# Later scatters behind the first up product, and small operations of a mixture-of-experts kernel in another order

**Trace summary.** One profiled execution on the slowest core, in us unless ns is written; L12 is line 12 of the kernel. 1 busy time (PEld: TensorE's weight loads), 2 busy tenths in 40 slices (PEclk: granted clock), 3 DMA queues, 4 the chain that ended last, 5 costly groups with the idle time before them and its releaser, 6 DMA issues.

```text
span 1350.5 us, 16616 instructions
## 1 busy us (share of the span) xinstructions
PE 1310.3 (97%) x6514; PEld 946.7 (70%) x6514; DVE 779.5 (58%) x780; ACT 682.7 (51%) x764; POOL 16.0 (1%) x23
## 2 busy tenths in 40 slices
PE   9998999999999899999999999999999999999996
PEld 7786788888797778863478873468883468885355
DVE  5555554445678688861188861168871058882026
ACT  6466644443869577730167750167760056771035
POOL 2200000000000000000000000000000000000000
PEclk9999999999999999999999999999999999999999
DMA  9611954343344489999999999999999999999990
GB/s 371 257 63 61 383 187 156 125 156 140 141 188 187 188 320 356 366 362 429 425 429 426 427 391 418 427 425 428 429 426 385 428 425 427 428 429 385 429 378 32
DMA packets 38085, 433.21 MB, mean 321 GB/s; under 512 B 4720, under 2 KB 4720, under 8 KB 6400
## 3 DMA queue, kind: packets, MB, share of 16 engines
q1 hardware_dynamic: 37280, 431.08, 77.5%
q10 hardware_dynamic: 576, 1.11, 0.2%
q0 software_dynamic: 160, 0.03, 0.0%
HBM read 431.15 MB, written 1.05 MB: 320 GB/s over the span
## 4 chain that ended last, share of the span: by engine, by line
PE 81%; DMA 6%; DVE 5%; ACT 5%; issue 2%; SPq 0%; POOL 0%; DVEq 0%; ACTq 0%
PE ps L532 19%; PE ps L522 18%; PE ps L524 18%; PE ps L972 13%; PE ps L984 4%; DMA raw<-in_expert_w 4%; DMA raw<-in_dense_w 3%; DVE w_lo L1611 2%; PE ps L878 1%; PE ps L896 1%; PE ps L942 1%; PE ps L835 1%; PE ps L673 1%; PE ps L621 1%; PE ps L613 1%
## 5 line engine op out<-in xcount | busy, mean ns | idle before, releaser
L1611 DVE TENSOR_TENSOR w_lo<-raw,w_hi 128x2048 fp32r<-128x2048 f32 x169 | 379.9, 2286 | 56.3 <-ACT w_hi L1076 45.3
L1076 ACT ACTIVATE w_hi<-raw 128x2048 fp32r<-128x2048 f32 x171 | 325.5, 1917 | 89.1 <-PE ps L532 79.1
L522 PE MATMUL ps<-w_hi,xh 128*128 128x512 f32 (+1 forms) x848 | 330.0, 391 | 5.0 <-DVE xl L1616 5.0
L524 PE MATMUL ps<-w_hi,xl 128*128 128x512 f32 (+1 forms) x848 | 326.7, 387 | 0.0
L532 PE MATMUL ps<-w_lo,xh 128*128 128x512 f32 (+1 forms) x848 | 219.8, 390 | 5.0 <-DVE w_lo L1611 4.3
L972 PE MATMUL ps<-raw,w_hi_p 128*64 128x512 f32 (+1 forms) x1024 | 196.8, 541 | 0.0
L1599 DVE TENSOR_TENSOR w_lo<-raw,w_hi 128x2048 fp32r<-128x2048 f32 (+1 forms) x66 | 150.2, 2279 | 72.4 <-PE ps L532 52.4
L522 PEld LDWEIGHTS ps<-w_hi,xh 128*128 128x128 f32 x848 | 160.0, 189 | 40.4 <-issue 9.0
L532 PEld LDWEIGHTS ps<-w_lo,xh 128*128 128x128 f32 x848 | 154.9, 188 | 44.8 <-DVE w_lo L1611 11.8
L524 PEld LDWEIGHTS ps<-w_hi,xl 128*128 128x128 f32 x848 | 159.9, 189 | 31.6 <-issue 0.2
L1061 ACT ACTIVATE w_hi<-raw 128x2048 fp32r<-128x2048 f32 (+1 forms) x66 | 124.5, 1894 | 75.3 <-PE ps L532 63.8
(11 more groups left out here) (304 smaller groups left out, 1021.9 us busy)
## 6 DMA issues: line engine op xcount, KB each, us to landing
raw<-in_expert_w SPq DMA_DIRECT2D x160, 2048.0 KB, 16.0
raw<-in_dense_w SPq DMA_DIRECT2D x71, 1024.0 KB, 7.8
raw<-in_expert_w SPq DMA_DIRECT2D x16, 1024.0 KB, 24.3
raw<-in_x_turned SPq DMA_DIRECT2D x2, 512.0 KB, 7.3
res<-in_x SPq DMA_DIRECT2D x2, 512.0 KB, 11.2
raw<-in_dense_w SPq DMA_DIRECT2D x2, 512.0 KB, 4.0
out<-xn SPq DMA_DIRECT2D x4, 256.0 KB, 2.5
region<-in_p_turned ACTq DMA_DIRECT2D x2, 256.0 KB, 6.1
```

Source lines behind the costliest of these rows:

```text
L522: pe.matmul(b, a_hi[:, k, t * P:(t + 1) * P], hi(u, off, w), start=(first and k == 0), stop=False, skip_group_check=True)
L524: pe.matmul(b, a_lo[:, k, t * P:(t + 1) * P], hi(u, off, w), start=False, stop=False, skip_group_check=True)
L1076: act.activation(w_hi[:, (U0 + u) % HI_RING, :], raw[:, s, off:off + UNIT], ACT.Copy).then_inc(hi_done, 1)
L1611: dve.tensor_tensor(w_lo[:, (U0 + u) % LO_RING, :], raw[:, s, off:off + UNIT], w_hi[:, (U0 + u) % HI_RING, :].bitcast(F32), ALU.subtract). ...
```

**Starting point.**

| what | us |
|---|---|
| median of three runs | 1352.42 (1350.79 to 1352.45) |
| the profiled execution's own time | 1352.23 |
| its span | 1350.5 |
| PE busy in the span | 1310.3 (97%) |
| DVE busy | 779.5 (58%) |
| ACT busy | 682.7 (51%) |
| first of the loads of a full item, pair 2 and pair 3, from the span's start | 861.50 and 1071.43 |

**Reference program.**

```python
logits = xt @ w_router
top_vals, top_idx = lax.top_k(logits, 2)
gates = softmax(top_vals)
# per expert block e, of the tokens that chose it:
hb = silu(xb @ w_gate[e]) * (xb @ w_up[e])          # 1024 -> 3584
ys = hb @ w_down[e]                                 # 3584 -> 1024
out = zeros.at[slot_tok].add(ys * slot_gate[:, None])
h = h + out
h = h + sigmoid(rmsnorm(h, ln_ple[1]) @ ple_w_gate[1]) * (p[1] @ ple_w_proj[1])
return rmsnorm(h, ln_final)
```

**Modification.** The scatter of the items before a full item, from the second pair on, goes from the middle of the first gate product to behind the first up product, into banks 4 to 7, and its adds on VectorE go behind the first product of gate and up and one more split. The turning of the selection goes from the first to the second step. In the first full item, the gates of the tokens and the placing of the experts go to the second step, and the second item's number behind that step's remainder. At the end, the last scatter comes after the four w_lo matmuls of the embedding's first product instead of before them; the split of unit 1 comes before the norm's xl; and the second half's squares write their unused output to sig, so that the gain product of the second half no longer waits for them.

```diff
--- before.py
+++ after.py
@@ -193,7 +193,9 @@
     moe_unit_abs = {n: [U0 + u for u in us] for n, us in moe_unit.items()}
     PAIR_STEPS = 2 * WIDE
     post_unit = {"pp": [U0], "pg0": [U0 + 1, U0 + 2], "pg1": [U0 + 3, U0 + 4]}
-    scatter_banks = (2, 6, 3, 7)
+
+
+    scatter_banks, late_scatter_banks = (2, 6, 3, 7), (4, 6, 5, 7)
     gate_banks, embedding_banks = [(4, 5, 6, 7), (2, 3, 6, 7)], [((0, 1), (2, 3)), ((0, 1), (4, 5))]
 
 
@@ -883,7 +885,7 @@
             moe_acc = [[4, 5]]
             dense_hid = TB * FSTEPS
 
-            def scatter(n):
+            def scatter(n, banks=scatter_banks):
 
 
                 pe.wait_ge(y_ready, n)
@@ -893,7 +895,7 @@
                 for t in range(TB):
                     for c in range(2):
                         for y in (y_h, y_l):
-                            mm = pe.matmul(bank(scatter_banks[2 * t + c]), selT[:, t, :], y[:, 4 * c:4 * c + 4, :],
+                            mm = pe.matmul(bank(banks[2 * t + c]), selT[:, t, :], y[:, 4 * c:4 * c + 4, :],
                                            start=(y is y_h), stop=(y is y_l))
                 mm.then_inc(scattered, 1)
 
@@ -923,18 +925,19 @@
 
                     pe.wait_ge(hid_ready, done + p)
                     project(moe_unit_abs["g", p], base, kind, CHUNK, xh, xl, 1, [banks[0]], KD,
-                            fresh=None if p else (gh_ready, gl_ready, (2 * it, 2 * pair), 4),
-                            between={(2, 1): lambda: scatter(it)} if p == 0 and not first else {})
+                            fresh=None if p else (gh_ready, gl_ready, (2 * it, 2 * pair), 4))
 
                     pe.wait_ge(hTh_ready, done + p)
                     pe.wait_ge(hTl_ready, rests + p)
-                    if p == 0 and not first:
-
-                        pe.wait_ge(res_added, 4 * it + 14)
                     project(moe_unit_abs["u", p], base, kind, CHUNK, xh, xl, 1, [banks[1]], KD)
                     if p:
+                        if p == 1 and not first:
+
+                            pe.wait_ge(res_added, 4 * it + 16)
                         down_full(p - 1)
-                    if p == (1 if first else 0):
+                    if p == 0 and not first:
+                        scatter(it, late_scatter_banks)
+                    if p == 1:
                         turn_sel(it)
                     pe.wait_ge(hid_ready, done + (p + 1))
                     for at in range(2 * w // P):
@@ -1033,7 +1036,7 @@
             pe.wait_ge(pTl_ready, pairs + 1)
             last_added = added(4 * items + 12)
             project(post_unit["pp"], base, "rows", D, tokens(pTh[1], 0), tokens(pTl[1], 0), 1, embedding_banks[1][:1], KP,
-                    between={(0, 0): lambda: scatter(items)}, done=first_embedding_done)
+                    between={(0, 1): lambda: scatter(items)}, done=first_embedding_done)
             project(post_unit["pp"], base, "rows", D, tokens(pTh[1], 1), tokens(pTl[1], 1), 1, embedding_banks[1][1:], KP,
                     between={(0, 0): lambda: turn(res, last_added, gate_banks[1], xT_psum, (0,))})
             turn(res, last_added, gate_banks[1], xT_psum, (1,))
@@ -1282,22 +1285,22 @@
                 act.activation(sig[:, t, :], ps[:, gate_banks[layer][2 * c + t], :], ACT.Sigmoid,
                                scale=ss[:, 6 + t:7 + t]).then_inc(gate_ready, 1)
 
-            def half_square(c, t, count):
+            def half_square(c, t, count, junk=xn):
 
                 act.wait_ge(res_added, count + (TB * c + t + 1))
                 h = slice(c * BANK, (c + 1) * BANK)
-                act.activation(xn[:, t, h], res[:, t, h], ACT.Square, accum_out=ss_half[:, c, t:t + 1]).then_inc(squared, 1)
+                act.activation(junk[:, t, 0:BANK] if c else xn[:, t, h], res[:, t, h], ACT.Square, accum_out=ss_half[:, c, t:t + 1]).then_inc(squared, 1)
 
             def embedding_ends(layer, used_to, added):
 
                 act.wait_ge(first_gate_done, layer + 1)
                 act.wait_ge(res_added, added + TB)
                 embedding_gate(layer, 1, 0)
-                half_square(1, 0, added)
+                half_square(1, 0, added, sig if layer else xn)
                 act.wait_ge(unit_used, used_to)
                 embedding_gate(layer, 1, 1)
                 load_root()
-                half_square(1, 1, added)
+                half_square(1, 1, added, sig if layer else xn)
 
             act.wait_ge(res_added, 8)
             norm_hi(2, PLE, range(4, 8))
@@ -2124,14 +2127,14 @@
                     if k % 4 == 3:
                         a.then_inc(gl_ready, 1)
 
-            def add_scattered(n):
+            def add_scattered(n, banks=scatter_banks):
 
                 dve.wait_ge(scattered, n)
 
                 dve.wait_ge(res_added, 4 * n + 12)
                 for c in range(2):
                     for t in range(TB):
-                        add_residual(scatter_banks[2 * t + c], t, c)
+                        add_residual(banks[2 * t + c], t, c)
 
             order_experts()
             split_moe(0, 0, 1)
@@ -2155,8 +2158,6 @@
                     if p == 0:
                         split_moe(pair, at, moe_unit["g", 0][-1] + 1)
                         at = moe_unit["g", 0][-1] + 1
-                        if not routed:
-                            add_scattered(it)
                     u = moe_unit["u", p][-1] + 1
                     split_moe(pair, at, u + 1)
                     at = max(at, u + 1)
@@ -2164,6 +2165,11 @@
                     dve.wait_ge(silu_done, done + (p + 1))
                     m3 = m_hid[:, 0:n].rearrange("p (b n) -> p b n", n=BANK)
                     dve.tensor_tensor(m3, m3, ps[:, 2 - b:2 - b + n // BANK, :], ALU.mult).then_inc(hid_ready, 1)
+                    if p == 0:
+                        split_moe(pair, at, at + 1)
+                        at += 1
+                        if not routed:
+                            add_scattered(it, late_scatter_banks)
                     if routed:
                         routed(2 * p)
                     if p == (3 if routed else 2):
@@ -2207,11 +2213,10 @@
                 weigh_item(it)
 
             def routed(j):
-                if j == 0:
+                if j == 2:
                     gates_of_tokens()
-                if j == 1:
                     place_experts()
-                if j == 2:
+                if j == 3:
                     second_item()
 
             full_item(0, routed)
@@ -2243,8 +2248,9 @@
                     dve.tensor_tensor(w_lo[:, u % LO_RING, :], raw[:, s, off:off + UNIT],
                                       w_hi[:, u % HI_RING, :].bitcast(F32), ALU.subtract).then_inc(lo_done, 1)
 
+            split_post(1, 2)
             norm_lo(5, PLE + 1, gate_banks[1])
-            split_post(1, 3)
+            split_post(2, 3)
             mean(5)
             rstd(5)
             split_post(3, 5)
@@ -2253,7 +2259,8 @@
 
                 dve.wait_ge(lnf_in, 16)
 
-                dve.wait_ge(squared, after_squares[5] + (TB * c + t + 1))
+                if c == 0:
+                    dve.wait_ge(squared, after_squares[5] + (t + 1))
                 dve.wait_ge(res_added, 4 * items + 16 + (TB * c + t + 1))
                 h = slice(c * BANK, (c + 1) * BANK)
                 dve.tensor_tensor(xn[:, t, h], res[:, t, h], lnf_row[:, h], ALU.mult).then_inc(gained_ready, 1)
```

**After the run.** Run time stayed within half a per cent, down by 0.34%.

| | before | after |
|---|---|---|
| median, us | 1352.01 (6 runs, 1350.79 to 1352.45) | 1346.14 (6 runs, 1345.16 to 1348.72) |
| profiled execution's own time, us | 1352.23 | 1345.16 |
| its span, us | 1350.5 | 1343.4 |
| PE busy, us | 1310.3 | 1305.9 |

The ratio is 0.9966, with a 95% interval of 0.9957 to 0.9976: 3.2 to 5.8 us of 1352, with its middle at 4.6 us. The 5.9 us between the two medians lie just outside it.

A forecast was written before the change was run, and what follows sets the result against it. The prediction took TensorE in the full item and loads in the half item to bound the kernel alternately from the second pair on. Its terms, 3.5 + 0.5 + 0.8 = 4.8 us, gave 1347.6 us, range 1345.2 to 1350.6.

The forecast's parts named there:

- 1.2 us per round for the stops: Start of each full item: TensorE's waits for VectorE's product and for one w_lo split go, 3 x 1.2 = 3.5 us gained.
- routing's small operations: First full item: same work one step later; bunching may cost TensorE what the first step gives back, counted as 0.
- its bad case: VectorE's work in long rows; splits starve TensorE by 2 us in each of three rounds and in the first item: 1355 us.
- The end, 1.3 us: End of the kernel: four w_lo matmuls before the last scatter, 0.5 us; gained product beside its square, 0.8 us.
- The picture of two alternating bounds: From the second pair on: TensorE busy nearly throughout the full item, outrunning loads in the half item; 24.83 us of transfer follows.
- The room that was forecast: Each round takes 209.9 us; its 88.1 MB would need about 206 us at 428 GB/s, leaving some 4 us.

**Why the prediction was right, and which of its terms were not.**

The kernel before took 1352.01 us and the changed one 1346.14 us; the forecast was 1347.6 us in a range of 1345.2 to 1350.6. The direction, the place and the mechanism were right; two terms of the sum were mis-sized, and one picture behind it was too simple.

**The main cause.** The experts run in pairs of a full and a half item, and a round runs from the first load of one pair to that of the next. In each of three rounds, at the start of the full item, TensorE stopped because VectorE had not yet made the product of gate and up, and it stopped because VectorE had added the scattered result before splitting the next weights. The change puts the scatter's eight matmuls (1.87 us) between the first up product and the transposes that wait for the product, and the adds behind it. With that part of the change alone the kernel took 1344.77 us against 1350.79 on the same chip, and its three rounds 6.1 us less, as much as with the whole change. With the scatter's matmuls put back inside the first gate product, and all else left changed, it took 1350.04 us, and TensorE waited 4.2 us for the product in three rounds. Sized as below, the wait for the product was 3.1 us of the 6.1 us, and the stops behind the adds were 2.7 us.

**The term that was mis-sized most: 1.2 us per round for the stops.** The forecast summed what the profile calls idle: 0.85 us for the product and 0.32 us for one split, 3.5 us in three rounds. The rounds gave 2.0 us each, 6.1 us. The timeline of the kernel before has the rest (start, duration, instruction, idle before it):

```profile
901.60 0.39 PE L522 MATMUL ps<-w_hi,xh 128*128 128x512 f32 x1
...
903.18 0.39 PE L524 MATMUL ps<-w_hi,xl 128*128 128x512 f32 x1
903.89 1.20 PE L532 MATMUL ps<-w_lo,xh 128*128 128x512 f32 x4 [0.32 <-DVE w_lo L1611]
904.93 0.39 PE L522 MATMUL ps<-w_hi,xh 128*128 128x512 f32 x1
...
907.67 0.39 PE L522 MATMUL ps<-w_hi,xh 128*128 128x512 f32 x1
...
910.39 0.39 PE L522 MATMUL ps<-w_hi,xh 128*128 128x512 f32 x1
...
913.11 0.38 PE L905 MATMUL ps<-ident,region 128*128 128x128 f32 x2
...
914.68 1.22 PE L942 MATMUL ps<-ident,region 128*128 128x128 f32 x8 [0.85 <-DVE region L2166]
915.66 0.47 PE L522 MATMUL ps<-w_hi,xh 128*128 128x512 f32 x1
...
918.51 0.39 PE L522 MATMUL ps<-w_hi,xh 128*128 128x512 f32 x1
...
920.48 1.19 PE L532 MATMUL ps<-w_lo,xh 128*128 128x512 f32 x4
921.51 0.40 PE L522 MATMUL ps<-w_hi,xh 128*128 128x512 f32 x1
```

A unit of twelve matmuls takes 2.72 us from its first start to the next unit's (as from 907.67 to 910.39). The one with the 0.32 us of idle takes 904.93 - 901.60 = 3.33 us: the stop costs 0.61 us. The one at 918.51 takes 3.00 us: a stop of 0.28 us that the waits don't list at all. The wait for the product is sized by the same group of matmuls where it runs without a wait, in the second step of the kernel after:

```profile
943.96 0.38 PE L907 MATMUL ps<-ident,region 128*128 128x128 f32 x2
...
944.55 1.18 PE L945 MATMUL ps<-ident,region 128*128 128x128 f32 x8
945.49 0.47 PE L524 MATMUL ps<-w_hi,xh 128*128 128x512 f32 x1
```

There the turning of the selection and the transposes take 945.49 - 943.96 = 1.53 us up to the next product; before, with the wait in them, they took 915.66 - 913.11 = 2.55 us. The wait costs 1.02 us. The three together are 0.61 + 0.28 + 1.02 = 1.91 us.

The rounds became 2.3, 1.7 and 2.0 us shorter. The spread comes from the stop at the second unit, which the change doesn't touch: it cost 1.36, 0.92 and 0.60 us before and 1.01, 1.18 and 0.54 us after. Without it the rounds became 1.98, 1.96 and 1.98 us shorter, against 1.17 us that the idle column lists.

The idle column misses the rest because it counts from a matmul's modelled end, 0.39 us behind its start, while undisturbed starts lie 0.23 us apart, and because the first matmuls behind a stop take longer to follow one another (four in 1.20 us instead of 1.07). The Trainium skill, Perfetto Trace Analysis, section "Tensor Engine Instruction (MATMUL, LD_WEIGHTS)", says that the profiler estimates a matmul's end instead of observing it; the trace agrees, with busy spans that overlap the next start by 0.16 us. The Trainium skill, TensorE: Matmul & The Clock Gate, section "Step-by-step: what each phase is for", says that the drain of one matmul hides under the fill of the next only in a stream; the 0.13 us more behind a stop agree in kind.

**A second term: routing's small operations, counted as 0.** They cost 1.2 us. From VectorE's first product to the first matmul of the half item the first item took 595.12 - 490.34 = 104.78 us before, 104.73 us with routing left alone, and 595.03 - 489.05 = 105.98 us after; the three other kernels with the moved routing have 105.95 to 105.98 us. TensorE's waits for w_lo in that item went from 1.8 to 3.3 us, in two stops both times. The waits of PE from 470 to 612 us, first of the kernel before:

```profile
PE ps L532 <- DVE w_lo L1611: 1.8, 2, 1.4
PE ps L942 <- DVE region L2166: 1.3, 1, 1.3
```

and then of the kernel after:

```profile
PE ps L534 <- DVE w_lo L1614: 3.3, 2, 1.9
PE ps L945 <- DVE region L2167: 1.3, 1, 1.3
```

The two stops in the timeline of the kernel after:

```profile
519.75 1.20 PE L534 MATMUL ps<-w_lo,region_r 128*128 128x512 f32 x4 [1.86 <-DVE w_lo L1614]
...
534.07 1.21 PE L534 MATMUL ps<-w_lo,xh 128*128 128x512 f32 x4 [1.48 <-DVE w_lo L1614]
```

The 16 small operations now stand in one row behind the second step's product and keep the next split from starting until 517.41, 4.0 us behind the product's start at 513.40; before they stood in two groups with the remainder mTl between them, and the first group ran inside VectorE's own wait for the transposes. The second item's eight stand right behind the second step's mTl, and the split behind them (531.72) is the other stop. There are two buffers for w_lo, so VectorE can be two units ahead of TensorE and no more, and one long row can cost more than two short ones. That the bunching is the reason is read from where the stops stand. The kernel with routing left alone also has one split back in its old place in that item, so no run shows the share of each. Bunching was what the forecast named as a danger; it put a number on it only in its bad case (2 us), and that case's 1355 us is some 0.6 us below what its own terms give (1347.6 + 8).

**The end, 1.3 us, was right.** From the moment at which the chain goes from the last awaited transfer on to ScalarE's work (1306.56 before and 1300.74 after) the rest of the kernel shrank from 1350.5 - 1306.56 = 43.9 us to 1343.4 - 1300.74 = 42.7 us. The gain product beside its square gives 0.76 us (from the start of the short root on ScalarE to the sum of the squares on VectorE: 1342.95 to 1344.64 before, 1336.64 to 1337.57 after), and the order of last scatter and splits 0.5 us (up to the last sigmoid on ScalarE, 1340.95 - 1306.56 = 34.4 us to 1334.65 - 1300.74 = 33.9 us). That is net of what was forecast: the early split does hold the normalization's xl back, and the first gate matmul comes 11.86 us instead of 11.28 us behind that moment, but its unit's w_lo is then ready without a stop, and the next unit starts 17.39 instead of 17.87 us behind it. The last transfer took 25.33 instead of 25.00 us, which is why only 0.95 us shows when one counts from the first load behind the last pair. From that load to the end the four kernels with the new end took 67.8 to 69.1 us, and the two with the old one, of which one has only the late scatter, 69.6 and 69.9 us: 1.3 us between the two means.

**The picture of two alternating bounds was too simple.** The chain of waits shows 25 us of transfer before each full item, and the forecast read that TensorE outruns the loads in the half item. Matmuls of 1.87 us added to each full item behind the first made the kernel 1350.58 us, with three rounds 5.9 us longer: paid in full. The same added to each of the four half items made it 1349.39 us, 5.0 us by the loads for 7.5 us of work: paid but for 2.3 us of stops at the second unit that they replaced. So the two bounds lie within that stop of each other, 0.5 to 1.2 us a round, and TensorE's time counts nearly everywhere in the round. The link of 25 us is a load of 1 MB that queues behind others (the median of such loads from issue to landing is 24.3 us in the kernel before, where one alone would take some 2.5 us at 428 GB/s, an estimate), not time in which TensorE stood still. And the load is issued when TensorE frees a slot in the half item, so what TensorE does there before comes ahead of the link. With the half items' scatter twice, no transfer was a link of the chain from 600 to 1275 us. The room that was forecast was there: the rounds after are 208.0, 208.2 and 207.4 us, still above the 206 us or so that their 88.1 MB take at 428 GB/s.

In sum 6.1 - 1.2 + 1.3 = 6.2 us by the traces, where 3.5 + 0 + 1.3 = 4.8 us was forecast. The medians lie 5.9 us apart, and the interval of the ratio is 3.2 to 5.8 us, so the traces' sum, one execution each, is rather on the high side. That 4.8 us came so near is in part luck: a first term that was 2.6 us too small and a second that left out 1.2 us offset each other in part.

**What to carry to other kernels.**

Independent matmuls that have to be done anyway belong where TensorE would wait for another engine's result, not in the middle of a product that runs without a stop: the same eight matmuls, with no work saved, were worth 4.8 us in three places, against the kernel that differed in nothing but their place. Size such a stop by the distance between starts against an undisturbed repetition of the same group, not by the idle column: here 2.0 us stood where 1.2 us was listed. When an engine can run ahead by a fixed number of buffers, moving its side work into one row is a risk to be priced; here 1.2 us came with such a move, though no run separates the row from the one split that moved with it.

**What the runs showed of the hardware.**

- A stop of TensorE in a stream of 128x512 fp32r matmuls cost 0.28 to 0.31 us more than its listed idle time: 0.32 us listed was 0.61 us, 0.62 us was 0.92 us, 0.87 us was 1.18 us, and one of 0.28 us wasn't listed. The stop between small matmuls and transposes, 0.85 us listed, was 1.02 us.
- A link of 25 us for a transfer in the chain didn't mean 25 us of slack or of waiting: 1.87 us of matmuls added in each half item, some 40 us ahead of that load's issue, cost 1.1 us a round.
- The profiled executions differed by 1.3 us or more ahead of any changed instruction (490.34 in the kernel before against 488.7 to 489.1 in the five others), as much as a term of this sum; whether that is the execution or the program's layout stays open. Only distances within one trace could size them.
